# Banded attention: where the rests of the finished heads are subtracted

**Trace summary.** How to read it: one execution, slowest core, us unless ns; L and a number is a source line. 1 busy time by engine, 2 the same in 40 slices (tenths; PEclk the granted TensorE clock), 3 DMA queues, 4 the chain that set the end, 5 groups by cost and what they waited for, 6 DMA issues and landing times.

```text
span 3675.4 us, 58161 instructions
## 1 busy us (share of the span) xinstructions
PE 3601.3 (98%) x19482; PEld 2948.1 (80%) x19482; DVE 2135.1 (58%) x3272; ACT 1832.1 (50%) x3517; POOL 1844.7 (50%) x1583
## 2 busy tenths in 40 slices
PE   9999999999999989999999999999999999999999
PEld 7877788888888767888888887788888997678887
DVE  6576742788635766427886664742236977743234
ACT  4565544434445664444444645843445653754343
POOL 4424673565544245735565763265564135145553
PEclk9999999999999999999999999999999999999999
DMA  4211241465322112414653422132223542012222
GB/s 145 94 64 41 75 144 63 154 192 190 105 92 86 64 41 84 145 59 163 192 188 109 143 89 90 59 104 97 97 92 119 175 166 81 2 58 86 97 97 86
DMA packets 106912, 388.58 MB, mean 106 GB/s; under 512 B 11856, under 2 KB 11984, under 8 KB 106320
## 3 DMA queue, kind: packets, MB, share of 16 engines
q1 hardware_dynamic: 87840, 318.81, 26.2%
q10 hardware_dynamic: 16416, 57.62, 4.7%
q0 software_dynamic: 2448, 9.43, 0.7%
HBM read 383.71 MB, written 2.10 MB: 105 GB/s over the span
## 4 chain that ended last, share of the span: by engine, by line
PE 74%; issue 13%; POOL 7%; DVE 4%; ACT 1%; ACTq 0%; POOLq 0%; DVEq 0%
PE ps L713 18%; PE ps L715 18%; PE ps L714 18%; POOL arena_parts L656 4%; PE ps L1207 2%; PE ps L2507 2%; PE ps L2530 2%; POOL arena_parts L666 1%; PE ps L2497 1%; PE ps L1226 1%; PE ps L1215 1%; POOL lines L440 1%; PE ps L1185 1%; PE ps L889 1%; PE ps L970 1%
## 5 line engine op out<-in xcount | busy, mean ns | idle before, releaser
L714 PE MATMUL ps<-arena_parts 128*128 128x512 f32 (+1 forms) x3148 | 1170.7, 372 | 0.0
L656 POOL TENSOR_TENSOR arena_parts<-ring,arena_parts 128x512 fp32r<-128x512 f32 x508 | 674.6, 1328 | 811.2 <-ACT arena_parts L633 809.1
L666 POOL TENSOR_TENSOR arena_parts<-ring,arena_parts 128x512 fp32r<-128x512 f32 x508 | 688.9, 1356 | 301.1 <-ACT arena_parts L642 300.0
L713 PE MATMUL ps<-h_parts,arena_parts 128*128 128x512 f32 x2080 | 814.5, 392 | 1.3 <-DVE arena_parts L563 1.2
L715 PE MATMUL ps<-h_parts,arena_parts 128*128 128x512 f32 x2080 | 809.4, 389 | 0.0
L1864 DVE SCALAR_TENSOR_TENSOR conv<-ps,cols,conv 128x511 f32<-128x511 f32 (+3 forms) x536 | 377.3, 705 | 536.9 <-ACT conv L1879 388.1
L714 PEld LDWEIGHTS ps<-arena_parts 128*128 128x128 f32 x3148 | 594.0, 189 | 104.4 <-issue 2.4
L633 ACT ACTIVATE arena_parts<-ring 128x512 fp32r<-128x512 f32 x574 | 360.2, 628 | 602.8 <-PE ps L715 570.8
L642 ACT ACTIVATE arena_parts<-ring 128x512 fp32r<-128x512 f32 x574 | 359.9, 627 | 596.2 <-PE ps L715 553.9
L713 PEld LDWEIGHTS ps<-h_parts,arena_parts 128*128 128x128 f32 x2080 | 390.5, 188 | 85.9 <-issue 3.3
L715 PEld LDWEIGHTS ps<-h_parts,arena_parts 128*128 128x128 f32 x2080 | 390.4, 188 | 81.0
(11 more groups left out here) (394 smaller groups left out, 6392.6 us busy)
## 6 DMA issues: line engine op xcount, KB each, us to landing
ring<-in_stream SPq DMA_DIRECT2D x606, 512.0 KB, 3.3
ctx<-in_mod ACTq DMA_DIRECT2D x48, 512.0 KB, 3.5
sq<-in_mod ACTq DMA_DIRECT2D x48, 512.0 KB, 3.4
sq<-in_bias POOLq DMA_DIRECT2D x8, 512.0 KB, 4.7
conv<-in_bias POOLq DMA_DIRECT2D x8, 512.0 KB, 4.5
arena<-in_mem ACTq DMA_DIRECT2D x2, 1024.0 KB, 5.7
out_y<-x ACTq DMA_DIRECT2D x8, 256.0 KB, 2.7
x<-in_x SPq DMA_DIRECT2D x4, 256.0 KB, 4.8
```

Of the source, the lines that this page charges most:

```text
L656: eng.tensor_tensor(side_of(lin, i, c, 0, to), side_of(lin, i, c, 0, raw), side_of(lin, i, c, 0, top), ALU.subtract)\
L666: eng.tensor_tensor(side_of(lin, i, c, 1, to), side_of(lin, i, c, 1, raw), side_of(lin, i, c, 1, top), ALU.subtract)\
L713: pe.matmul(out, w_h, x_h, start=start, stop=False)
L714: pe.matmul(out, w_h, x_r, start=False, stop=False)
```

**Old kernel.**

- median of 3 runs: 3674.49 us (3672.79 to 3674.63)
- the profiled execution: 3677.19 us, of which the span is 3675.4 us
- busy over the span: TensorE 3601.3 us (98%), VectorE 2135.1 (58%), ScalarE 1832.1 (50%), GpSimd 1844.7 (50%)
- granted TensorE clock, mean: 0.993 of full speed
- the stage (first scores to last values): about 3124 to 3263 us of the span

**Reference program.**

```python
s = jnp.einsum('...qngd,...knd->...ngqk', q, k) * (HEAD_DIM ** -0.5)
s = jnp.where(mask, s, NEG_INF)                      # band of 128, all context keys
s = jnp.concatenate([s, sink_col], axis=-1)
p = jax.nn.softmax(s, axis=-1)[..., :-1]
out = jnp.einsum('...ngqk,...knd->...qngd', p, v)    # then out @ w_o
```

**Patch.** The helper that makes the rest takes the engine as an argument. In the banded attention the rests of pairs 0 to 6 are issued on GpSimd, behind `duo_wide_pool` of the third block of the next pair (v = 6, 10, ... 30), with the same wait for `o_high`. VectorE makes only the last pair's rest, and waits before it until the rests of the other seven pairs are counted. The neighbourhood attention of the layer before uses the same helper with VectorE, as it did.

```diff
-        def o_rest_dve(dve, at, top, to, of_):
-            dve.wait_ge(S["o_high"], at + 1)
-            dve.tensor_tensor(to, of_, top.bitcast(F32), ALU.subtract).then_inc(S["o_rest"], 1)
+        def o_rest(eng, at, top, to, of_):
+            eng.wait_ge(S["o_high"], at + 1)
+            eng.tensor_tensor(to, of_, top.bitcast(F32), ALU.subtract).then_inc(S["o_rest"], 1)
...
         def swa_pool(pool):
...
                 duo_wide_pool(pool, SWA, v)
                 if v % QB == QB - 1 and p + 2 < PAIRS:
                     cross(p + 2)
+                if v % QB == QB - 2 and p > 0:
+                    o_rest(pool, O_SWA + p - 1, o_high[:, p - 1, :], h_parts[:, p - 1, :], h[:, p - 1, :])
                 early_rest_pool(pool, L["o", 1], v - (blocks - SWA_UNITS))
...
         def swa_dve(dve):
...
                 if n >= 3:
                     out(n - 3)
-                if n % per == 4 and n > per:
-                    rest_of_pair(n // per - 1)
+            dve.wait_ge(S["o_rest"], O_SWA + PAIRS - 1)
             rest_of_pair(PAIRS - 1)
```

More of the change, by code:

```diff
@@ L2694, in rest_of_pair @@
                 top, of_, to = (oc_high, hc, hc_parts) if context else (o_high, h, h_parts)
-                o_rest_dve(dve, O_NA + p * 2 + context, top[:, p, :], to[:, p, :], of_[:, p, :])
+                o_rest(dve, O_NA + p * 2 + context, top[:, p, :], to[:, p, :], of_[:, p, :])
             N = len(NA.units)
@@ L2862, in rest_of_pair @@
             def rest_of_pair(p):
-                o_rest_dve(dve, O_SWA + p, o_high[:, p, :], h_parts[:, p, :], h[:, p, :])
-            N, per = len(SWA.units), len(SWA.units) // PAIRS
+                o_rest(dve, O_SWA + p, o_high[:, p, :], h_parts[:, p, :], h[:, p, :])
+            N = len(SWA.units)
             for n in range(N + 3):
```

**Outcome.** Change in run time: +0.14%.

The changed kernel takes 3678.55 us (median of 20 runs, 3673.8 to 3684.16). The kernel before, run beside it, takes 3672.67 us (20 runs, 3669.03 to 3678.68). The ratio is 1.0014, 95% interval 1.0009 to 1.002: about 5.1 us slower (the two medians are 5.9 us apart), where 5.48 us (1.0015) were forecast.

A forecast was written before the change was run, and what follows sets the result against it. The prediction took TensorE as the bound, with one detour per pair through ScalarE and VectorE. Its terms, 6.96 - 0.27 - 1.21 = 5.48, added to the median 3674.49 gave 3680.0 us; the 8-in-10 range was 3672.5 to 3686.0.

The forecast's parts named there:

- What bounds: Whole kernel and this stage: TensorE busy 98%; once per pair the chain detours through ScalarE and VectorE's rest (0.69 us).
- the 0.07 us of slack: From ScalarE's `esink` to TensorE's turn: 2.64 us here against 2.57 in a stalled pair, so 0.07 us of delay is absorbed.
- Removed from VectorE: Six middle pairs: exponentials up to 1.07 us earlier, TensorE gains 0.45, kept only if nothing behind the wide copy comes later.
- Added to GpSimd: Six middle pairs: a 1.28 us subtraction delays `sink_in` by 1.23, making TensorE 1.16 us late per pair, 6.96 in all.
- One sign: Expected in the profile after: fourth blocks' `sink_in` 1.2 us behind the wide copy instead of 0.25.
- ScalarE's wait before `esink`: Sign expected in the profile after: ScalarE idle near 2.1 us there instead of 0.88.
- The item for p = 4: Pair p = 4: a VectorE issue stall before the mask would be covered, -0.27 us (bounds 0 and -0.27).
- The last pair: Third block of p = 7: without VectorE's 1.76 us rest, TensorE's wait before its turn goes, -1.21 us (bounds 0 and -1.76).
- The sum: Whole kernel: 6.96 - 0.27 - 1.21 = 5.48 us slower, 0.15%, within the 0.2% taken as indistinguishable from no change.
- A, the subtraction is stretched: GpSimd's subtraction lengthened beside VectorE's work, needing about 1.6 us; at the full end +11.7 us, 3686.2; chance 0.14.
- B, the delay is hidden: Late `sink_in` costs nothing and the gain of 0.45 us per pair stays: -3.9 us, 3670.6; chance 0.11.
- C, the clock falls: TensorE's idle time of about 1.0 to 1.5 us per pair lowers its clock: +20.5 us, 3695.0; chance 0.05.

The follow-up runs named there:

- e3: Changed kernel with the fourth block's `sink_in` moved ahead of the third block's wide copy, the rest left in place: 3668.89 us, 0.9984 of the kernel before.
- e7: Changed kernel with the fourth block's `sink_in` ahead of the third's wide copy and the rest ahead of the third's total: 3668.31 us, 0.9984 of before.
- e5: Kernel before, rests kept on VectorE, plus an unused same-size GpSimd subtraction behind the third block's wide copy: 3678.35 us, 1.0014 of before.
- e1: Changed kernel with GpSimd's rest moved ahead, between the third block's `sink_in` and its total: 3672.68 us, 0.9994 of the kernel before.
- e6: Changed kernel with ScalarE's `esink` of fourth blocks moved behind the next pair's first exponentials, GpSimd's order unchanged: 3671.07 us, 0.9995 of the kernel before.
- e2: Changed kernel with 256 of the rest's 512 columns moved ahead of the third block's total, the others left: 3675.22 us, 0.9996 of the kernel before.
- e4: Kernel before, rests on VectorE, with the fourth block's `sink_in` moved ahead of the third block's wide copy: 3672.38 us, 0.9992 of before.

**Why the prediction was right.**

**What bounds.** Right: the rest was on the chain, and so was the place on GpSimd where it went. GpSimd's 4.02 us of 20 were no room, since what counted was the 0.07 us of slack behind one instruction.

**Removed from VectorE.** The mask did not move: it starts 3.58 us behind the high part (3170.70 - 3167.12), where it was 3.59 (3173.69 - 3170.10). The step said that TensorE could use at most 0.45 us, and that it would keep them only if nothing behind the wide copy came later. e3 and e7 show the 0.45 (15.83 - 15.40 = 0.43), the changed kernel shows that nothing of it is kept, and e5 shows the same period with the rest still on VectorE. But that condition is not enough, as e1 shows: there nothing behind the wide copy comes later, and 0.08 us are kept, about the slack. To keep the 0.45, `sink_in` has to come earlier, as in e3.

**Added to GpSimd.** 1.28 us were taken, and 1.27 measured for the usual one; the delay of `sink_in` is 3174.21 - 3172.99 = 1.22 where 1.23 was taken. Less 0.07 the step gave 1.16 per pair, and the periods grew by 16.98 - 15.83 = 1.15.

The prediction measured this delay at the turn. The long wait in brackets, 1.38 us, stands at the scores ahead of the turn (3176.04), but the turn is the place that sets the amount. The two rows of the kernel before, for the pair of the earlier trace rows:

```profile
3178.00 0.48 PE L2492 MATMUL ps<-arena 64*128 64x256 f32 x1
...
3178.85 1.09 PE L2507 MATMUL ps<-const,arena 128*128 128x128 f32 x8
```

From `esink` to these scores are 1.60 us in the changed kernel and were 1.80 (3178.00 - 3176.20), so 1.22 us of delay makes the scores later by only 1.02. From `esink` to the turn are 2.60 us (3177.04 - 3174.44) and were 2.65 (3178.85 - 3176.20), so the turn is later by 1.17, and that is what the period shows. In the changed kernel the turn starts 0.14 us behind the end of ScalarE's copy (3175.88 + 1.02), as it does in the last pair of the earlier trace rows, where the row names the copy as what the turn waited for; in the pair of the earlier trace rows it was 0.20. No bracket stands at the turn, since the scores ahead of it end, by the model, between the two.

One sign was stated wrongly: `sink_in` 1.2 us behind the wide copy. By the prediction's own numbers it is 0.25 + 1.23 = 1.48, and 1.47 was measured. ScalarE's wait before `esink` is 2.35 us, where near 2.1 was named: 0.88 and 1.23 make 2.11, and e5, where nothing but the addition happens, has 2.11; the 0.24 more come in the changed kernel, where the rest is off VectorE as well, and cost the period nothing (16.98 in both).

**The item for p = 4.** 0.27 us were taken off. That period was 16.10 and is 16.98 like the others: 0.88 more, where 1.16 - 0.27 = 0.89 was due. e5 shows that it is the removal that covers the stall: with the rest left on VectorE that period is 17.32, not 16.98. The six periods are 6.73 us longer by the trace, 6.69 by the sum.

**The last pair.** This is the term that was mis-sized: -1.21, measured 7.40 - 8.78 = -1.38, inside the bounds of 0 and -1.76. The turn that waited 1.21 us has no wait left (3257.95). The traces show where nearly all of the other 0.17 us went. The bracket counts idle time from the modelled end of the product ahead of the turn:

```profile
3255.11 0.39 PE L715 MATMUL ps<-arena_parts 128*128 128x512 f32 x1
```

That row is of the kernel before, 1.59 us ahead of the turn at 3256.70. In the changed kernel the same product starts at 3257.72 and the turn 0.23 us behind it, ahead of the product's modelled end. So the vanished wait was worth 1.59 - 0.23 = 1.36 us, 0.15 more than the bracket said. That the gain is the removal's is shown by e5 (8.78, rest kept on VectorE) against e6 (7.40).

**The sum** was +5.48, and the stretch grew by 5.35; by the runs 0.0014 x 3672.67 = 5.1 us, with an interval of 3.3 to 7.3. The prediction took 0.2% for the least that a measurement can tell from no change; the 20 runs on each side told 0.14%.

**The rivals.** *A, the subtraction is stretched*: all seven take 1271 to 1294 ns, far from 1.6. *B, the delay is hidden*: it is not, but it could have been, and B's price for that was wrong. B had the full 0.45 us a pair, so a period of 15.38; without any delay of `sink_in` e1 has 15.75. e6 does part of what B would have needed, ScalarE's exponentials ahead of `esink`, and gets 15.83; only e3 and e7, with `sink_in` itself earlier, come to 15.40. *C, the clock falls*: it stays at 1.00 in the stretches shown, with 1.38 us of idle time in each pair.

**What to carry to other kernels.**

Before moving an instruction to an engine with time to spare, look at what is queued behind its new place and who waits for that: here 1.27 us on an engine busy for a fifth of the time cost 1.15 us per pair, and the same instruction two places earlier cost nothing. If an engine's wait vanishes and the time does not, look for a second way of almost the same length: neither half of e3 gave the usual pair more than 0.08 us, and both together gave 0.43. Where an engine works in order, try moving the small instruction that others wait for: e3 kept the large one in its place.

**What the runs showed of the hardware.**

**VectorE held by GpSimd.** In e3 VectorE's sink step starts at 3169.01 and takes 0.38 us instead of 0.16, to 3169.39; GpSimd's rest beside it goes from 3168.11 to 3169.38. The step takes 0.38 or 0.39 us at this place in all six middle pairs, and 0.16 at the other places. In the changed kernel the same step takes 0.16, as it waits for the `sink_in` behind that rest. The Trainium skill, "SBUF — State Buffer", section "SBUF: two separate sides", states that a VectorE operation with two SBUF inputs and a GpSimd operation that reads SBUF hold a shared port pair in turn, each for its whole instruction; this row agrees, the two ends being 0.01 us apart. The prediction looked for the other direction, a GpSimd subtraction held by this step, and no row shows it. The 0.22 us cost e3 nothing, as the chain is all TensorE's there.

**The clock behind the same wait.** At the start of the stage TensorE stands without work for 2.50 us in each of the nine profiled executions. Over the 5 us behind that wait the granted clock was 0.50, the 1.2 GHz level, in seven of them (before, e1, e2, e4, e5, e6, e7) and 1.00, the 2.4 GHz level, in two (after, e3). From the first scores to the first high part the seven took 29.63 to 30.11 us, the two 27.55 and 27.19. So a wait of this length does not settle by itself which level follows, and a difference of 2.4 us between two profiled executions can be this alone: up to that wait the nine kernels issue the same work, so it is not the change.

**Half the columns are not half the time.** On GpSimd 512 columns took 1.27 us and 256 took 0.73 (e2), so that splitting the rest in two costs 0.19 us of GpSimd's time.
